# Five sets of expert weight buffers: which experts the fifth set takes, in what order the weights are fetched, and seven experts written out ahead of TensorE's loop

### What is the reference?

```python
def hmoe(x, p):            # top-1 group of 4, then top-2 experts of its 8
    ...
    for e in range(N_EXPERTS):                     # 32 experts, EXPERT_FF = 256
        hid = jax.nn.silu(t @ p["w_gate"][e]) * (t @ p["w_up"][e])
        out = out + (hid @ p["w_down"][e]) * combine[:, e:e + 1]
```

### What was edited?

Set 0 takes expert 5 when expert 0 is through, and expert 31 when expert 5 is through; the fetch of expert 31 stands last on the queue, behind that of expert 30. Experts 6 to 30 go round in sets 1 to 4. TensorE's code has experts 0 to 6 written out, a loop of six turns for 7 to 30 with the same body of four, and 31 written out behind it. What is computed, and the number of bytes fetched, stay the same.

```diff
--- before.py
+++ after.py
@@ -50,6 +50,7 @@
 PASSES = -(-T // CAP)
 SETS = 5
 BODY = 4
+FRONT = 7
 SKIP = float(1 << 12)
 FAR = -1e30
 O_STEP = NT + 2
@@ -524,10 +525,14 @@
                     (4, 0), (4, 1), (4, 2)]
 
         def set_of(n):
-            return 0 if n in (0, NE - 1) else 1 + (n - 1) % BODY
+            if n in (0, SETS, NE - 1):
+                return 0
+            return n if n < SETS else 1 + (n - SETS - 1) % BODY
 
         def load_no(n):
-            return (0 if n == 0 else 1) if set_of(n) == 0 else (n - 1) // BODY
+            if set_of(n) == 0:
+                return (0, SETS, NE - 1).index(n)
+            return 0 if n < SETS else 1 + (n - SETS - 1) // BODY
 
         LOADS = [len([n for n in range(NE) if set_of(n) == s]) for s in range(SETS)]
 
@@ -675,13 +680,15 @@
                     for s in range(SETS):
                         for part in range(3):
                             load_part(s, s, part)
-                reload(p, 0, NE - 1, used_by=0)
-                whole = (NE - 1 - SETS) // BODY
+                for n in range(SETS, 2 * SETS):
+                    reload(p, 0, n, used_by=n - SETS)
+                whole = (NE - 1 - 2 * SETS) // BODY
                 with sp.Fori(0, whole) as i:
-                    for n in range(SETS, SETS + BODY):
+                    for n in range(2 * SETS, 2 * SETS + BODY):
                         reload(p, i, n, used_by=n - BODY)
-                for n in range(SETS + BODY * whole, NE - 1):
+                for n in range(2 * SETS + BODY * whole, NE - 1):
                     reload(p, 0, n, used_by=n - BODY)
+                reload(p, 0, NE - 1, used_by=SETS)
 
             def rows_scattered(p):
                 first = p * (LAST + 1)
@@ -1447,17 +1454,18 @@
                 if not again:
                     pe.wait_ge(last_copied, 2)
                 gate_up(N0 + 1, 1, 0, p)
-                turns = (NE - 4) // BODY
+                for n in range(2, FRONT):
+                    turn_x(p * (NE // 2) + n // 2, n % 2)
+                    down_rows(N0 + n - 1, n - 1, 0, p)
+                    gate_up(N0 + n, n, 0, p)
+                turns = (NE - 1 - FRONT) // BODY
                 with pe.Fori(0, turns) as i:
-                    for n in range(2, 2 + BODY):
+                    for n in range(FRONT, FRONT + BODY):
                         turn_x(p * (NE // 2) + i * (BODY // 2) + n // 2, n % 2)
-                        if n == 2:
-                            down_rows(N0 + i * BODY + 1, BODY + 1, i - 1, p)
-                        else:
-                            down_rows(N0 + i * BODY + (n - 1), n - 1, i, p)
+                        down_rows(N0 + i * BODY + (n - 1), n - 1, i, p)
                         gate_up(N0 + i * BODY + n, n, i, p)
                 hint = None if again else pe.mark_branch_hint_location()
-                for n in range(NE - 2, NE):
+                for n in range(FRONT + BODY * turns, NE):
                     turn_x(p * (NE // 2) + n // 2, n % 2)
                     down_rows(N0 + n - 1, n - 1, 0, p)
                     gate_up(N0 + n, n, 0, p)
```

### What did one profiled run look like?

One profiled execution on the slowest core, in us unless ns is written; L12 is line 12 of the kernel. 1 busy time (PEld: TensorE's weight loads), 2 busy tenths in 40 slices (PEclk: granted clock), 3 DMA queues, 4 the chain that ended last, 5 costly groups with the idle time before them and its releaser, 6 DMA issues.

```text
span 833.6 us, 21384 instructions
## 1 busy us (share of the span) xinstructions
PE 795.0 (95%) x9014; PEld 648.3 (78%) x9014; DVE 472.9 (57%) x1100; ACT 205.2 (25%) x459; POOL 105.6 (13%) x170
## 2 busy tenths in 40 slices
PE   4999999999999999999999999699999999999996
PEld 3778877877888888777888888587778878788762
DVE  5999987327541133401221443766677777777748
ACT  5103225334221000112221321132222222222214
POOL 1000100013120000000000000122222323223200
PEclk9999999999999999999999999789999999999999
DMA  9531361121213920241011252599999999999956
GB/s 324 225 84 32 49 211 50 52 68 62 90 51 122 377 94 1 77 177 50 1 51 51 76 182 97 219 354 407 391 398 400 405 386 398 393 390 399 371 169 241
DMA packets 43653, 166.29 MB, mean 199 GB/s; under 512 B 16336, under 2 KB 21328, under 8 KB 26768
## 3 DMA queue, kind: packets, MB, share of 16 engines
q1 hardware_dynamic: 32912, 150.36, 48.0%
q0 software_dynamic: 6144, 9.45, 3.4%
q10 hardware_dynamic: 4544, 5.73, 2.0%
HBM read 156.80 MB, written 17.88 MB: 210 GB/s over the span
## 4 chain that ended last, share of the span: by engine, by line
PE 84%; DMA 7%; DVE 5%; ACT 2%; issue 2%; SPq 0%; POOLq 0%; DVEq 0%; ACTq 0%
PE bank L919 18%; PE bank L1403 15%; PE bank L1207 13%; PE bank L1419 9%; PE bank L900 4%; PE bank L1128 4%; DMA weight_ring<-in_w_up 3%; PE bank L1118 3%; PE bank L951 3%; PE bank L1274 2%; PE bank L1068 2%; PE bank L1194 2%; PE bank L1247 2%; DMA region_g<-expert_rows 1%; DMA ffn_rows<-row_stage 1%
## 5 line engine op out<-in xcount | busy, mean ns | idle before, releaser
L919 PE MATMUL bank<-act_a,weight_ring 128*128 128x288 f32 x640 | 157.3, 406 | 0.5 <-ACT act_a L1502 0.5
L2385 DVE STREAM_TRANSPOSE region_t<-region_r 32x128 f32<-32x128 f32 x372 | 151.4, 407 | 6.8 <-DMA region_r<-ffn_rows,gather_now 0.6
L919 PEld LDWEIGHTS bank<-act_a,weight_ring 128*128 128x128 f32 x640 | 120.9, 190 | 33.3 <-ACT act_a L1502 0.6
L1207 PE MATMUL bank<-weight_ring,act_b 128*128 128x256 f32 x512 | 111.8, 379 | 0.0
L1207 PEld LDWEIGHTS bank<-weight_ring,act_b 128*128 128x128 f32 x512 | 96.8, 190 | 13.0
L1839 DVE TENSOR_TENSOR region_u<-region_u,bank 128x512 f32<-128x512 f32 (+1 forms) x30 | 20.3, 685 | 87.7 <-PE bank L1207 69.4
L1403 PE MATMUL bank<-region_t,weight_ring 128*64 128x80 f32 x1536 | 56.8, 233 | 1.7 <-issue 1.5
L1403 PEld LDWEIGHTS bank<-region_t,weight_ring 128*64 128x64 f32 x1536 | 54.5, 139 | 5.0 <-issue 4.7
L2347 DVE TENSOR_REDUCE score_max<-bank 128x2 f32<-128x512 f32 (+1 forms) x10 | 6.4, 637 | 65.3 <-PE bank L1247 61.5
L1403 PEld LDWEIGHTS bank<-region_t,region_g 128*64 128x64 f32 x1024 | 36.7, 138 | 4.8 <-issue 4.8
L1403 PE MATMUL bank<-region_t,region_g 128*64 128x80 f32 x1024 | 38.8, 234 | 1.3 <-issue 1.3
(11 more groups left out here) (370 smaller groups left out, 1194.6 us busy)
## 6 DMA issues: line engine op xcount, KB each, us to landing
weight_ring<-in_w_chunks SPq DMA_DIRECT2D x28, 1024.0 KB, 7.8
weight_ring<-in_w_up SPq DMA_DIRECT2D x17, 1024.0 KB, 11.7
weight_ring<-in_w_down SPq DMA_DIRECT2D x10, 1024.0 KB, 11.2
region_g<-in_w_up SPq DMA_DIRECT2D x8, 1024.0 KB
region_g<-in_w_gate SPq DMA_DIRECT2D x8, 1024.0 KB, 10.5
conv_io<-in_w_gate SPq DMA_DIRECT2D x8, 1024.0 KB, 11.3
conv_io<-in_w_down SPq DMA_DIRECT2D x8, 1024.0 KB
weight_ring<-in_w_gate SPq DMA_DIRECT2D x7, 1024.0 KB, 8.9
```

The lines of the kernel that those rows point to most:

```text
L919: m = pe.matmul(ps[:, 0:HALF], slot(c)[:, k, P * (mt % 2):P * (mt % 2 + 1)], x[:, k, HALF * h:HALF * (h + 1)], start=(k == 0), stop=(k == ...
L1207: m = pe.matmul(ps[0:L, CW * cc:CW * (cc + 1)], x[:, k, t0:t0 + L], slot(c)[:, k, :], start=(k == 0), stop=(k == KD - 1))
L2385: m = dve.transpose(xgT[b][DB * part:DB * (part + 1), 0:4, DB * blk:DB * (blk + 1)], xg[b][DB * blk:DB * (blk + 1), CW * part:CW * (part + 1)]
```

### How fast was the old version?

| what | value |
|---|---|
| median of 3 runs | 835.45 us (833.12 to 837.8) |
| profiled execution | 835.4 us, span 833.6 us |
| PE (TensorE matmul) busy | 795.0 us, 95% of the span |
| DMA queue of SyncE (with others of its kind) | 150.36 MB, 48.0% of 16 engines' span |
| chain that ended last | PE 84%, DMA 7%, DVE 5%, ACT 2%, issue 2% |

### Faster or slower?

The edit hardly moved the run time (+0.49%).

The changed kernel takes 841.95 us (median of five runs, 840.27 to 843.69), the kernel before 837.01 us (median of five runs, 833.12 to 838.10). The ratio is 1.0049, with a 95% interval of 1.0028 to 1.0069: about 4 us slower by the ratio, 4.9 us by the medians.

The account below looks back on a forecast made before the run. The prediction took TensorE and the DMA engines both to be at their limit where the change acts. From 835.45 us it took 0.4 for the wait and loop return and added 5.0 for fresh code: 840.0 us, from 835.0 to 844.0.

Parts of the forecast that it names:

- TensorE and the DMA engines are both at their limit, and weights are late only once, by 0.20 us: Experts' loop: TensorE needs 8.15 and 7.92 us per expert, DMA share 1.02 late; only expert 30's up matrix makes TensorE wait.
- Five more experts run as fresh code, at 1 us each: Experts 2 to 10: nine run as first-time code where four did, halting for instructions behind the weights; costs 5 us.
- a price of 1.8 us: Halts per expert read from the loop's first turn before the change: experts 3 to 5 took 29.08 us, not 23.8.
- The wait for expert 30's up matrix goes, because it is fetched ahead of expert 31: Late in the loop: fetching expert 30 ahead of expert 31 removes TensorE's 0.20 us wait.
- One return of the loop less: TensorE's loop: one return to the top goes, saving 0.23 us; with the wait, about 0.4 us.
- The sum, 4.6 us slower, 840.0 us: Whole kernel: 835.45 - 0.4 + 5.0, or 840.0 us; slower by over 0.5% had chance 0.52.
- The other side: halts belong to the entry of a loop, 830.8 us: Rival: written-out experts run at 7.92 us, the loop's first turn loses only 1 us, not 5.3; faster by over 0.5%: 0.12.

### Why was the prediction right, and where its terms were off?

The main cause, first: the change made the kernel slower because more experts run as code that TensorE executes for the first time ("fresh code") while the weights fill the DMA engines, and TensorE then halts for its instructions. An undisturbed expert takes 7.91 us; beyond nine times that, experts 2 to 10 lost 9.5 us after the change and 6.1 us before (returns and entries of the loop included, 0.25 us each). With the weights' transfers cut to a quarter both kernels took the same, 831.74 and 831.87 us, and the loss fell to 0.3 and 0.8 us; that shows that the whole difference hangs on the competition with the weights. With the written-out code alone, sets and order as before, the kernel was slower by 0.7%; with the order alone (expert 31 fetched last, all else as before) it was 0.2% faster.

*TensorE and the DMA engines are both at their limit, and weights are late only once, by 0.20 us.* Right as a reading: the DMA share was 1.02 late in the loop before and after, and no wait for weights is left in the changed kernel.

*Five more experts run as fresh code, at 1 us each.* The mechanism was right, the size too large: without the loop's returns and entries the nine experts lost 3.9 us more than before, 0.8 us for each of the five. (In the whole program the fresh experts grow by four only, since expert 30 was fresh before; it showed no halt, so leaving it out cost nothing.) The 1 us came from a price of 1.8 us, shrunk because the empty set would leave the DMA engines a gap. The gap is real: behind expert 5 the DMA share fell to 0.14, and expert 6 ran its fresh code in 7.91 us. But it explains little. With the written-out code alone, and so without that gap, experts 2 to 10 lost 10.5 us, only 1.0 us more. It was the 1.8 us that was too high: it was read over experts 3 to 5, the worst three, and over all four of the loop's first turn it is 1.4 us, loop entry included. That 1 us came near is in part luck. With fifteen experts written out, each of the eight added ones cost 1.0 us, 0.8 without one stretch at a lower granted clock.

*The wait for expert 30's up matrix goes, because it is fetched ahead of expert 31.* The wait went, but this reason failed. With the order alone changed it stayed, 0.34 us; with the code alone changed, and expert 31 still fetched ahead, it went. Counted from the first turning matmul of the experts, that matrix lands at 251.6 us before the change (793.32 - 541.75) and 251.8 us after it (issued at 768.90, 26.1 us to land, less 543.23). It came no sooner; TensorE came 3 us later. The fetch was issued 3.3 us later, once expert 26 had used the buffer, and landed 3.1 us quicker (26.1 us and not 29.2), so the two cancel. Nor does the quicker landing come from the order: with the code alone changed it took 24.2 us, with expert 31 ahead of it. In all four kernels that matrix lands 251.2 to 251.8 us after the first turning matmul, whatever the order.

*One return of the loop less.* True of the whole loop, six entries and returns and not seven. It lies in experts 2 to 10, which have two fewer; experts 11 to 30 have one more and still took 0.3 us less, because the wait was worth more than its 0.20 us of idle time: expert 30 took 8.34 us before the change and 7.91 after it. Return and wait together gave back 0.8 us (0.5 in experts 2 to 10, 0.3 behind them), where 0.4 was forecast.

*The sum, 4.6 us slower, 840.0 us.* The ratio of 1.0049 is 4.1 us on 837.0, and its interval of 2.3 to 5.8 us holds the forecast. But its terms come out smaller in the trace: 3.9 us lost and 0.8 given back make 3.1 us between expert 0 and expert 31, the part that the change acts on. The rest of the 4.9 us between the profiles lies mostly ahead of the experts, in work that the change leaves as it was, so that the sum came so near is in part luck. The measured 841.95 us lies in the range of 835.0 to 844.0, and 2 us above the point partly because the kernel before, too, had a median of 837.01 in its five runs and not 835.45. The measured 0.49% falls just within 0.5%, to which a chance of 0.36 was given against 0.52 for more than that; its interval, 0.28 to 0.69%, holds both.

*The other side: halts belong to the entry of a loop, 830.8 us.* This fell: experts 3 and 5, written out, halted 1.36 and 1.27 us.

One thing is explained only in part. Experts 30 and 31 of the kernel before were fresh code too, and their timeline shows no such halts. Of the packets of instructions behind the loop, one had come at 629.67 us, 158 us ahead of expert 30, and two more at 792.78 and 799.94, when the DMA share had fallen to 0.81 (790 to 795 us) and 0.15 (795 to 800). That the early one held expert 30's code fits these times, but no run shows it.

### What carries over to other kernels?

Writing out turns of a loop isn't free where a kernel streams weights at the DMA engines' full rate: the instructions come by DMA too (44 packets, 0.72 MB in the changed kernel), and an expert of 8 us that ran for the first time cost 0.8 to 1.0 us more than one in a later turn of the loop. Look for idle time that nothing in the profile explains, inside a row of equal matmuls and at even distances, and set it beside the DMA share of that stretch and the times of the instruction queue's packets. And a fetch that is moved back in the queue helps the one ahead of it only if the DMA engines don't run dry elsewhere: leaving a buffer empty costs lead.

### What did the runs show of the hardware?

Instructions came in pieces of fixed size: halts every 124 to 127 matmuls (each with its weight load), or a multiple of that, and 0.62 MB in 38 packets, 16 KB each. The Trainium skill, page "Runtime: NRT & Kernel Launch", section "Instruction fetch mechanics", says that instruction memory is refilled in blocks of 16 KiB, which it counts as 256 instructions, over a DMA queue of the sequencer's own; the traces agree, 126 matmuls and 126 loads being 252. The same section of the Trainium skill says that crossing a block is mostly hidden, and gives the taken branch, which breaks the fetch, as one reason why kernels prefer to be unrolled. With the weights' transfers cut to a quarter the first holds (0.3 us lost over nine experts). Beside the whole weights a kernel did better with the loop: fresh code cost up to 2.3 us at one halt, while a return of the loop cost 0.25 us, and over four returns (642.05 to 805.06 us of the changed kernel) no packet of instructions came at all; the measurement decides.

Behind a long halt TensorE's clock fell in two runs and stayed in others. With only the fetch of expert 31 moved to the end of the queue, a halt of 2.32 us was followed by a granted clock of 0.79 from 595 to 600 us and 0.87 over the next 5 us, that is, part of them at 1.2 GHz and not 2.4, and the 48 matmuls of a `down_rows` took 4.49 us in place of 2.80:

```profile
595.85 0.92 PE L1403 MATMUL bank<-region_t,region_g 128*64 128x80 f32 x20 [2.32 <-issue]
...
597.55 4.49 PE L1419 MATMUL bank<-conv_io,row_stage 128*32 128x256 f32 x48 [0.18 <-issue]
```

```profile
595.00:600.00 5.00, 3.97 (x52) 2.94 (x55) 2.74 (x7) 0.44 (x1) 0.04 (x1) 0.79 0.79 265
```

With fifteen experts written out ahead of the loop the same followed a halt of 1.61 us (4.48 us, clock 0.71 from 655 to 660 us). With the written-out code alone, a halt of 1.92 us was followed by a clock of 1.00, and so was one of 1.71 us in the changed kernel. What makes the difference, these runs don't show.
